# Loading the expert down weights four rows at a time, with the up product's column groups taken in fours

## The chip, the cores and the metric

The kernel runs on one core of a Trainium2 chip. The metric is the device time of one execution in microseconds (us). The kernel before was run three times: 1297.58, 1299.07 and 1299.83 us, so its median is 1299.07 us. Besides, one execution was taken with the hardware profiler.

## The reference, cut to what matters

One layer of a streaming encoder works on 256 tokens of 1024 channels: a token mixer (attention beside a linear recurrence), and then a mixture of 32 experts, of which each token goes to four. The change lies in the experts. For every expert and the tokens sent to it the reference computes

```python
hu = t_pad[tok] @ w_up[e] + b_up[e]                  # w_up[e]: 1024 x 2048
x_glu = jnp.minimum(hu[:, 0::2], SWIGLU_LIMIT)       # even columns
x_lin = jnp.clip(hu[:, 1::2], -SWIGLU_LIMIT, SWIGLU_LIMIT)   # odd columns
act = x_glu * jax.nn.sigmoid(SWIGLU_ALPHA * x_glu) * (x_lin + 1.0)
return act @ w_down[e] + b_down[e]                   # w_down[e]: 1024 x 1024
```

All is float32. The up weights of one expert are 8 MB, the down weights 4 MB, so the 32 experts need 384 MB.

## The kernel before

The token mixer takes the first 270 us or so; the routing follows, and the experts take the rest. The tokens of an expert are cut into items of at most 32 tokens; here there are 53 items for the 32 experts, so that some experts have one item and others two, three or more.

**The ring.** All expert weights pass through `ring`, 22 slots of 128 partitions x 2048 floats (1 MB each). An expert takes 12 slots in six pairs: four pairs of up weights, two pairs of down weights. The six loads of one expert are issued by SyncE in that order (lines 426 to 447, up at L440, down at L443), 2 MB each, one load per pair of slots. A load waits only for the pair of slots to be free: `pair_used`, which TensorE raises when the last item of the expert that held the slots has used them. So the ring holds 1.8 experts, and the loads run ahead of TensorE by as much. Each pair has its own arrival semaphore `w_pair`.

**The layout.** `up_v` (L342) gives a partition two neighbouring rows of the up matrix, which in DRAM are 16 KB in one piece. `down_v` (L343) also gives a partition two neighbouring rows, but a down row is only 4 KB, so this is 8 KB in one piece, and a load of a pair of slots takes two such pieces per partition (q and q + 1), 256 rows apart.

**TensorE.** For each expert there are two loops over its items. The first calls `up`: one item's 32 tokens are the stationary operand (128 x 32), and the 2048 columns of an up row are split into four column groups of 512, which run abreast in the four 32-column strips of the array, so that group c lands in partitions 32c to 32c + 31 of the PSUM tile `hu`. A bf16 product with the bias (L1094) opens the sum, eight rows of slots (k) follow (L1104), and in float32 each matmul is two instructions. The first loop also turns, gathers and transposes the next item's tokens (L973, L965, L1086). VectorE then takes even and odd columns of `hu` apart (L1549, L1550), and ScalarE and VectorE form `act`. A transpose (L1086) puts it into `actT`, where block b and strip q hold the activations whose numbers belong to the down row that slot q has in its half b. The second loop calls `combine` (L1067, adds the previous item's rows into the output) and `down` (L1121): for q in 0 to 3 and b in 0, 1 it multiplies strip q of block b with half b of slot q.

So which activation stands in which strip is fixed by the columns that `up` gives to column group c: 512c to 512c + 511. That is where the order of the up columns and the order of the down rows hang together.

Of the kernel before, what the change touches and what calls it, by code (L numbers as in the profile page):

```python
# [22 lines left out]
P = 128  # L23
D = 1024
KT = D // P
# [4 lines left out]
E = 32  # L30
# [19 lines left out]
PER = 12  # L50
# [9 lines left out]
def hybrid_block(nc, x, c, w_ada, b_ada, g_pre_mix, g_post_mix, w_in, b_in, w_conv, b_conv, w_rg_a, b_rg_a,  # L60
                 w_rg_x, b_rg_x, lru_lambda, attn_sinks, w_br_attn, w_br_lru, w_mix_out, g_pre_moe, g_post_moe,
                 w_router, b_router, w_up, b_up, w_down, b_down, out):
    with ExitStack() as ctx:
# [3 lines left out]
        def sem(name):  # L67
            return ctx.enter_context(nc.semaphore(name))
# [3 lines left out]
        ring = store[:, 0:SLOTS * 2048].rearrange("p (s n) -> p s n", s=SLOTS)  # L72
# [114 lines left out]
        bsel = sp_t[:, :, :].rearrange("p a k -> p (a k)")[0:3 * E, 0:CAP // 2].bitcast(BF16)  # L187
# [8 lines left out]
        b_up_parts = mod_mul[0:3 * E, 1:3, :].rearrange("p a b -> p (a b)").bitcast(BF16)  # L196
# [105 lines left out]
        w_pair = [sem(f"w_pair{k}") for k in range(SLOTS // 2)]  # L302
# [37 lines left out]
        square_v = {n: w.rearrange("l (k p) (c n) -> (l c) p k n", p=P, c=2)  # L340
                    for n, w in (("attn", w_br_attn), ("lru", w_br_lru), ("mix", w_mix_out))}
        up_v = w_up.rearrange("l e (k p a) f -> (l e) p k (a f)", p=P, a=2)  # L342
        down_v = w_down.rearrange("l e (q p a) f -> (l e) p q (a f)", p=P, a=2)  # L343
        row = lambda v: v.rearrange("l (k p) -> (l k) p", p=P)

        def loads():
# [25 lines left out]
        def used_before(n):  # L372

            return n - sum(a < n for a in ADA_LATE)
# [6 lines left out]
        def slot_of(p, j):  # L381

            return (PER * p + j) % SLOTS, (PER * p + j) // SLOTS

        def pair_at(k):

            return ring[:, k:k + 2, :].rearrange("p a f -> p (a f)")
# [9 lines left out]
        @block.sync  # L397
        def _(sp):
            sp.dma_start(c_col[:, :], c.rearrange("b (p k) -> (b p) k", k=KT)).then_inc(c_in, 16)
            sp.dma_start(x_tok[:, :, :], x_v).then_inc(x_in, 16)  # L400
            for n, (dst, src) in enumerate(plan):
                if n >= BAYS:
                    held_by = n - BAYS
                    if held_by not in ADA_LATE:
                        sp.wait_ge(load_used, used_before(held_by) + 1)
                    elif ADA_LATE.index(held_by) % 4 == 3:
                        sp.wait_ge(mod_done, ADA_LATE.index(held_by) // 4 + 1)
                    else:
                        sp.wait_ge(ada_used, ADA_LATE.index(held_by) - ADA_LATE.index(held_by) // 4 + 1)
                sp.dma_start(dst, src).then_inc(bay_in[n % BAYS], 16)  # L410

            sp.wait_ge(hg_ready, 1)
            for k in (8, 10):
                sp.dma_start(ring[:, k:k + 2, :], down_v[0, :, k - 8:k - 6, :]).then_inc(w_pair[k // 2], 16)
            for n in range(L_LRU, L_END):
                sp.wait_ge(load_used, used_before(n) + 1)
                k = 2 * (n % BAYS)
                sp.dma_start(pair_at(k), up_v[0, :, k // 2, :]).then_inc(w_pair[k // 2], 16)
            sp.wait_ge(x1_ready, 2 * TH)
            sp.dma_start(out_v, x_tok[:, :, :]).then_inc(x1_kept, 16)  # L420
            sp.wait_ge(tab_ready, 1)
            items_then = None
            for p in range(1, E):
                items_before, items_then = items_then, sp.value_load(tab[0:1, p:p + 1], min_val=1, max_val=ITEMS - 2)
                e = sp.value_load(tab[0:1, p + T_ID:p + T_ID + 1], min_val=1, max_val=E - 1)
                for j in range(0, PER, 2):
                    k, used = slot_of(p, j)
                    if used:
                        held_by, held_as = divmod(PER * p + j - SLOTS, PER)
                        sp.wait_ge(pair_used[held_as // 2], items_then if held_by == p - 1 else items_before)  # L430
                    elif k == 12:
                        sp.wait_ge(sel_ready, 1)
                    elif k == 18:
                        sp.wait_ge(x1_kept, 16)
                        sp.wait_ge(gateT_ready, 1)
                    elif k == 20:
                        sp.wait_ge(posT_done, 2)
                    if j < KT:
                        src = up_v[bass.ds(e, 1), :, j // 2, :].rearrange("e p f -> (e p) f")
                        sp.dma_start(pair_at(k), src).then_inc(w_pair[k // 2], 16)  # L440
                    elif p < E - 1 or j < PER - 2:
                        src = down_v[bass.ds(e, 1), :, j - KT:j - KT + 2, :].rearrange("e p q f -> (e p) q f")
                        sp.dma_start(ring[:, k:k + 2, :], src).then_inc(w_pair[k // 2], 16)  # L443
                    else:
                        for q in range(2):
                            src = down_v[bass.ds(e, 1), :, 2 + q, :].rearrange("e p f -> (e p) f")
                            sp.dma_start(ring[:, k + q, :], src).then_inc(w_last if q else w_pair[k // 2], 16)
            sp.wait_ge(down_done, items_then)
            sp.dma_start(x1, out_v).then_inc(x1_back, 16)
# [309 lines left out]
        def _(pe):  # L759
# [121 lines left out]
            for t in range(T_END):  # L881
# [5 lines left out]
                j = (t - T_S) // 2  # L887
# [54 lines left out]
            for h in range(TH):  # L942
                if h == 1:
                    pe.wait_ge(spread_copied, 6)
                for cc in range(2):
                    w = bay[(L_MIX + cc) % BAYS].rearrange("p (k n) -> p k n", k=KT)
                    for k in range(KT):
                        ins = pe.matmul(bank[2 * h + cc][:, :], glT[:, k, P * h:P * h + P], w[:, k, :],  # L948
                                        start=(k == 0), stop=(k == KT - 1))
# [6 lines left out]
            hu, dn = bank[4], bank[6]  # L956
# [32 lines left out]
            for h in range(TH):  # L989
# [6 lines left out]
                for k in range(KT):  # L996
                    if k == 0:
                        pe.wait_ge(u2T_ready, h + 1)
                    elif k == 4:
                        if h == 0:  # L1000
# [3 lines left out]
                                    start=(k == 0), stop=(k == KT - 1))  # L1004
# [78 lines left out]
            def turn_act(i):  # L1083
                pe.wait_ge(act_ready, i + 2)
                for b in range(2):
                    ins = pe.transpose(act_turned[:, P * b:P * b + P], act_sb[:, P * b:P * b + P], ident[:, :])  # L1086
                ins.then_inc(actT_done, 1)

            def up(i, first, p):

                pe.wait_ge(bsel_ready, p + 1)
                pe.wait_ge(xg_ready, i + 1)
                for c in range(4):
                    pe.matmul(hu[32 * c:32 * c + 32, :], bsel[:, :], b_up_parts[:, 512 * c:512 * c + 512],  # L1094
                              start=True, stop=False, skip_group_check=True, tile_position=(0, 32 * c))
                for k in range(KT):
                    if k == 3:
                        pe.wait_ge(ohgT_ready, first + 1)
                        turn_act(i - 1)
                    at, use = slot_of(p, k)  # L1100
                    if k % 2 == 0:
                        pe.wait_ge(w_pair[at // 2], 16 * use + 16)
                    for c in range(4):
                        ins = pe.matmul(hu[32 * c:32 * c + 32, :], xgT[:, k % 2, k // 2, :],  # L1104
                                        ring[:, at, 512 * c:512 * c + 512], start=False, stop=(k == KT - 1),
                                        skip_group_check=True, tile_position=(0, 32 * c))
                    if k % 2:
                        ins.then_inc(pair_used[k // 2], 1)
# [23 lines left out]
            def spread_gate2(end):  # L1132

                pe.wait_ge(act_ready, end + 1)
                pe.wait_ge(xg_copied, end + 2)
                for to, (at, kept, _) in zip((4, 7), gate2_rows):
                    ins = pe.matmul(bank[to][:, :], ones[at:at + 1, :], kept, start=True, stop=True, tile_position=(at, 0))
                ins.then_inc(gate2_done, 1)
# [6 lines left out]
            for p in range(E):  # L1145
                with pe.Fori(first, end) as i:
                    up(i, first, p)
                    pe.wait_ge(rows_ready, first + 1)
                    turn_gathered(i + 1)
                    gather(i + 2)  # L1150
                    if p < E - 1:
                        following = end_of(p + 1)
                turn_act(end - 1)
                if p == 0:
                    zero_y()
                if p == 1:
                    biases()
                if p == E - 1:
                    spread_gate2(end)
                with pe.Fori(first, end) as i:  # L1160
                    combine(i - 1).then_inc(comb_done, 1)
                    down(i, p)
                    pe.wait_ge(act_stored, end)
                    turn_hot(i + 1)
                first, end = end, following
# [4 lines left out]
        def _(v):  # L1170
# [220 lines left out]
            for _, kept, row2 in gate2_rows:  # L1391
                link(v.tensor_copy(kept, row2))
# [246 lines left out]
```

## Time and profile before

| What | Value |
|---|---|
| median of three runs | 1299.07 us |
| the profiled execution | 1299.56 us |
| its span, first to last instruction | 1297.9 us |
| mean granted TensorE clock | 0.956 |
| TensorE matmuls (PE) | 1125.4 us, 87% of the span |
| VectorE (DVE), ScalarE (ACT), GpSimd (POOL) | 28%, 20%, 4% |
| bytes moved | 468.94 MB, 361 GB/s over the span |
| up loads | 128 of 2048 KB, 36.1 us from issue to landing (median) |
| down loads | 63 of 2048 KB, 33.0 us, and two of 1024 KB |

Times in the rows are us from the first instruction. Between span and time of the execution lie 1.7 us. DMA share is the mean busy share of the 16 DMA engines (a little over 1 where transfers overlap). In the chain of waits a DMA piece begins where the load was issued and ends where it landed; loads of one queue go one after another, so such a piece also holds the loads that were queued before it. PEclk 1.00 is 2.4 GHz, 0.50 is 1.2 GHz.

### The profile page before, as it was taken

The page shows a single profiled execution, that of the slowest core. Times are in us where ns is not written, and L with a number is a line of the kernel's source. Part 1 is how long each engine was busy: PE and PEld are TensorE (multiplying, and loading weights), DVE is VectorE, ACT ScalarE, POOL GpSimd, SP SyncE. Part 2 cuts the span into 40 slices and gives each one's busy share as a digit, 9 for nine tenths or more (in the row PEclk, how much of TensorE's full clock was granted, in tenths as well). Part 3 has the DMA queues.
Part 4 walks back from the last instruction along what each step waited for, and adds up shares of the span by engine and source line. Part 5 has one row for each costly group of instructions (what it writes and reads, how often), then busy time and mean ns, then how long its engine had stood idle before and what let it go on. Part 6 is the DMA issues. An engine that isn't in the chain of part 4 may idle for free.

```text
span 1297.9 us, 27127 instructions
## 1 busy us (share of the span) xinstructions
PE 1125.4 (87%) x10651; PEld 549.8 (42%) x10651; DVE 369.0 (28%) x887; ACT 257.6 (20%) x552; POOL 45.8 (4%) x114
## 2 busy tenths in 40 slices
PE   4999989999999796688999799997696987889996
PEld 1887767875444232132434224342132431324342
DVE  1467677744411121021212012121011210212123
ACT  1216854202111110011111111111011110111112
POOL 3000001023000000000000000000000000000000
PEclk9999999999998998898999999999898998979998
DMA  9976535573799999999999997899999999999996
GB/s 372 329 261 243 211 123 188 178 273 134 313 393 426 424 428 424 425 426 428 416 383 425 424 425 294 362 426 424 423 426 424 426 426 425 425 427 418 376 426 254
DMA packets 60512, 468.94 MB, mean 361 GB/s; under 512 B 5470, under 2 KB 6728, under 8 KB 24568
## 3 DMA queue, kind: packets, MB, share of 16 engines
q1 hardware_dynamic: 57760, 465.59, 87.1%
q10 hardware_dynamic: 2312, 1.72, 0.4%
q8 instruction: 58, 0.95, 0.3%
q0 software_dynamic: 368, 0.57, 0.2%
q14 instruction: 14, 0.11, 0.0%
HBM read 465.76 MB, written 2.10 MB: 360 GB/s over the span
## 4 chain that ended last, share of the span: by engine, by line
PE 60%; DMA 26%; DVE 5%; ACT 3%; SPq 3%; issue 2%; DVEq 0%; ACTq 0%
DMA store<-in_w_up_dram 23%; PE gate_ps L1104 21%; PE bank L1121 11%; PE y_ps L828 8%; PE y_ps L916 4%; PE y_ps L1067 4%; SPq L440 2%; PE y_ps L948 2%; PE bank L965 2%; DMA store<-in_w_in_dram 2%; PE gate_ps L1086 2%; DMA store<-in_w_ada_dram 2%; PE gate_ps L1094 1%; ACT L705 1%; PE bank L973 1%
## 5 line engine op out<-in xcount | busy, mean ns | idle before, releaser
L1104 PE MATMUL gate_ps<-store,mod_add 128*32 128x512 f32 x3392 | 419.7, 632 | 82.0 <-DMA store<-in_w_up_dram 82.0
L1104 PEld LDWEIGHTS gate_ps<-store,mod_add 128*32 128x32 f32 x3392 | 101.4, 112 | 318.7 <-issue 192.1
L1121 PE MATMUL bank<-store,mod_add 128*32 128x256 f32 x3392 | 199.0, 385 | 7.6 <-DMA store<-in_w_down_dram 7.5
L1549 DVE TENSOR_SCALAR mod_add<-gate_ps 128x256 f32<-128x256 f32 x53 | 22.5, 425 | 542.7 <-PE gate_ps L1104 542.7
L828 PE MATMUL y_ps<-store 128*128 128x256 f32 x656 | 148.5, 384 | 2.5 <-PE y_ps L828 1.2
L1121 PEld LDWEIGHTS bank<-store,mod_add 128*32 128x32 f32 x3392 | 104.7, 111 | 94.5 <-issue 21.6
L828 PEld LDWEIGHTS y_ps<-store 128*128 128x128 f32 x656 | 123.9, 192 | 23.7 <-issue 6.9
L705 ACT ACT_TABLE_LOAD x32 | 41.1, 1283 | 380.1 <-PE bank L973 380.1
L1086 PE MATMUL gate_ps<-ident,mod_add 128*128 128x128 f32 x170 | 38.7, 311 | 35.4 <-DVE mod_add L1558 35.4
L710 ACT ACTIVATE bd<-bank 128x256 f32<-128x256 f32 x53 | 20.3, 383 | 246.3 <-PE bank L1121 246.3
L1067 PE MATMUL y_ps<-bd,mod_add 32*128 32x256 f32 x864 | 64.4, 409 | 3.7 <-PE y_ps L1055 0.3
L1574 DVE COPY mod_add<-gate_ps 128x256 f32<-128x256 f32 x53 | 22.5, 425 | 151.1 <-PE y_ps L1067 151.1
L965 PE MATMUL bank<-page_g,soft 128*32 128x256 f32 x880 | 61.0, 397 | 0.4 <-DVE soft L1529 0.4
L1086 PEld LDWEIGHTS gate_ps<-ident,mod_add 128*128 128x128 f32 x170 | 17.6, 145 | 98.3 <-DVE mod_add L1558 50.8
L1067 PEld LDWEIGHTS y_ps<-bd,mod_add 32*128 32x128 f32 x864 | 40.9, 188 | 16.2 <-ACT bd L710 8.2
L705 ACT ACTIVATE mod_add<-mod_add 128x256 f32<-128x256 f32 x53 | 22.1, 417 | 92.2 <-DVE mod_add L1549 91.9
L526 POOL CAST sp_t<-item_sel 96x32 bf16 x31 | 6.4, 206 | 942.6 <-PE gate_ps L1104 942.6
L965 PEld LDWEIGHTS bank<-page_g,soft 128*32 128x32 f32 x880 | 23.5, 112 | 20.8 <-issue 11.0
L973 PEld LDWEIGHTS bank<-ident,mod_add 128*128 128x128 f32 x108 | 11.4, 146 | 49.3 <-issue 49.3
L692 ACT ACTIVATE mod_add<-bank 128x256 f32<-128x256 f32 x55 | 21.1, 383 | 47.3 <-DVE mod_add L1558 43.9
L1558 DVE TENSOR_TENSOR mod_add<-mod_add 128x256 f32<-128x256 f32 x53 | 22.5, 425 | 27.4 <-ACT mod_add L705 26.6
L916 PE MATMUL y_ps<-store 128*128 128x256 f32 x128 | 28.1, 380 | 1.0 <-ACT store L595 0.7
(328 smaller groups left out, 892.6 us busy)
## 6 DMA issues: line engine op xcount, KB each, us to landing
store<-in_w_up_dram SPq DMA_DIRECT2D x128, 2048.0 KB, 36.1
store<-in_w_down_dram SPq DMA_DIRECT2D x63, 2048.0 KB, 33.0
store<-in_w_ada_dram SPq DMA_DIRECT2D x12, 2048.0 KB, 12.7
store<-in_w_in_dram SPq DMA_DIRECT2D x10, 2048.0 KB, 9.5
store<-in_w_br_attn_dram SPq DMA_DIRECT2D x2, 2048.0 KB, 7.7
store<-in_w_br_lru_dram SPq DMA_DIRECT2D x2, 2048.0 KB, 8.0
store<-in_w_mix_out_dram SPq DMA_DIRECT2D x2, 2048.0 KB, 8.3
store<-in_w_down_dram SPq DMA_DIRECT2D x2, 1024.0 KB, 31.1
```

The source lines that it names most:

```text
L440: sp.dma_start(pair_at(k), src).then_inc(w_pair[k // 2], 16)
L705: a.activation(sig, glu, ACT.Sigmoid, scale=ALPHA).then_inc(sig_ready, 1)
L828: ins = pe.matmul(proj[t % 2], w[:, k, :], uT[:, k, :], start=(k == 0), stop=(k == KT - 1))
L916: ins = pe.matmul(proj[q % 2], w[:, k, :], src[:, k, :], start=(k == 0), stop=(k == KT - 1))
L948: ins = pe.matmul(bank[2 * h + cc][:, :], glT[:, k, P * h:P * h + P], w[:, k, :], start=(k == 0), stop=(k == KT - 1))
L965: ins = pe.matmul(gathered[32 * c:32 * c + 32, :], oh[:, h, :], u2[:, h, 256 * c:256 * c + 256], start=(h == 0), stop=(h == TH - 1), tile_ ...
L973: ins = pe.transpose(turned[:, P * b:P * b + P], xg_tok[:, P * b:P * b + P], ident[:, :])
L1067: ins = pe.matmul(y_ps[:, r, 256 * h:256 * h + 256], ohgT[part, P * h:P * h + P], rows[part, :], start=False, stop=False, skip_group_check ...
L1086: ins = pe.transpose(act_turned[:, P * b:P * b + P], act_sb[:, P * b:P * b + P], ident[:, :])
L1104: ins = pe.matmul(hu[32 * c:32 * c + 32, :], xgT[:, k % 2, k // 2, :], ring[:, at, 512 * c:512 * c + 512], start=False, stop=(k == KT - 1) ...
L1121: ins = pe.matmul(dn[32 * r:32 * r + 32, 0:256], actT[:, P * b + 32 * q:P * b + 32 * q + 32], ring[:, at, D * b + 256 * r:D * b + 256 * r ...
L1549: v.tensor_scalar(in_rows(glu), hu_parts[:, 0, :, :], LIMIT, None, ALU.min).then_inc(glu_ready, 1)
```

## The change

A partition now gets four neighbouring down rows, 16 KB in one piece, and a down load of two slots takes one such piece per partition. Slot KT + q then holds, at partition p, the rows 512 (q // 2) + 4p + 2 (q % 2) and the one after it. To give the matching activations to strip q, `up` takes the columns of group c no longer as 512 in a row but as 128 groups of four floats, of which each second group is skipped: groups c = 0 and 1 share the first 1024 columns in turns, c = 2 and 3 the last 1024. The bias product takes its columns in the same way. The order inside `hu`, the activation and the second loop are as before. The number of instructions, of loads and of bytes does not change. The very last pair of the last expert is still loaded in two halves of 8 KB per partition.

```diff
-        down_v = w_down.rearrange("l e (q p a) f -> (l e) p q (a f)", p=P, a=2)
+        down_v = w_down.rearrange("l e (m p a) f -> (l e) p m (a f)", p=P, a=4)
...
             for k in (8, 10):
-                sp.dma_start(ring[:, k:k + 2, :], down_v[0, :, k - 8:k - 6, :]).then_inc(w_pair[k // 2], 16)
+                sp.dma_start(pair_at(k), down_v[0, :, (k - 8) // 2, :]).then_inc(w_pair[k // 2], 16)
...
-                    if j < KT:
-                        src = up_v[bass.ds(e, 1), :, j // 2, :].rearrange("e p f -> (e p) f")
-                        sp.dma_start(pair_at(k), src).then_inc(w_pair[k // 2], 16)
-                    elif p < E - 1 or j < PER - 2:
-                        src = down_v[bass.ds(e, 1), :, j - KT:j - KT + 2, :].rearrange("e p q f -> (e p) q f")
-                        sp.dma_start(ring[:, k:k + 2, :], src).then_inc(w_pair[k // 2], 16)
+                    if p < E - 1 or j < PER - 2:
+                        rows_of = up_v[bass.ds(e, 1), :, j // 2, :] if j < KT else down_v[bass.ds(e, 1), :, (j - KT) // 2, :]
+                        sp.dma_start(pair_at(k), rows_of.rearrange("e p f -> (e p) f")).then_inc(w_pair[k // 2], 16)
                     else:
                         for q in range(2):
-                            src = down_v[bass.ds(e, 1), :, 2 + q, :].rearrange("e p f -> (e p) f")
+                            src = down_v[bass.ds(e, 1), :, 1, 2048 * q:2048 * q + 2048].rearrange("e p f -> (e p) f")
...
+            def in_fours(of, c):
+                half = of[:, D * (c // 2):D * (c // 2) + D]
+                return half.rearrange("p (n r e) -> p n r e", r=2, e=4)[:, :, c % 2, :]
...
-                    pe.matmul(hu[32 * c:32 * c + 32, :], bsel[:, :], b_up_parts[:, 512 * c:512 * c + 512],
+                    pe.matmul(hu[32 * c:32 * c + 32, :], bsel[:, :], in_fours(b_up_parts, c),
...
-                                        ring[:, at, 512 * c:512 * c + 512], start=False, stop=(k == KT - 1),
+                                        in_fours(ring[:, at, :], c), start=False, stop=(k == KT - 1),
```

## Rows read from the trace of the kernel before

**Rows 1.** The page, 40 equal slices: the DMA engines' busy share in tenths.
```profile
DMA  9976535573799999999999997899999999999996
```

**Rows 2.** Stretches: us, engines' busy time (x instructions), PEclk, DMA share, GB/s.
```profile
379.20:380.80 1.60, 1.60 (x36) 1.00 (x32) 0.16 (x1) 0.00 (x0) 0.00 (x0) 1.00 0.20 82
...
646.90:651.90 5.00, 4.87 (x86) 2.76 (x78) 0.98 (x3) 0.80 (x2) 0.00 (x0) 1.00 0.38 161
...
803.40:815.20 11.80, 11.53 (x196) 6.58 (x188) 1.96 (x6) 1.60 (x4) 0.00 (x0) 1.00 0.01 6
...
1199.00:1204.80 5.80, 5.67 (x102) 3.23 (x94) 0.99 (x3) 0.80 (x2) 0.00 (x0) 1.00 0.41 175
```

**Rows 3.** Chain of waits, 560 to 1298: start, us, what; last DMA pieces, last product.
```profile
561.90 35.58 DMA store<-in_w_up_dram
...
712.68 35.96 DMA store<-in_w_up_dram
...
1113.82 36.63 DMA store<-in_w_up_dram
...
1281.56 5.89 PE bank L1121 x64
```

**Rows 4.** Timeline, TensorE, 880 to 960: start, us, what, [idle before <-releaser].
```profile
897.16 3.50 PE L1104 MATMUL gate_ps<-store,mod_add 128*32 128x512 f32 x16 [2.28 <-DMA store<-in_w_up_dram]
...
911.86 1.92 PE L1104 MATMUL gate_ps<-store,mod_add 128*32 128x512 f32 x16 [1.43 <-DMA store<-in_w_up_dram]
921.81 1.93 PE L1121 MATMUL bank<-store,mod_add 128*32 128x256 f32 x32 [1.89 <-DMA store<-in_w_down_dram]
```

**Rows 5.** Stretches as in rows 2: down loads alone (first four), up loads alone (last).
```profile
388.70:396.30 7.60, 6.21 (x45) 3.83 (x38) 1.84 (x5) 2.56 (x5) 0.21 (x1) 0.93 1.01 428
659.20:667.30 8.10, 6.71 (x99) 3.27 (x94) 2.83 (x8) 2.56 (x5) 0.21 (x1) 1.00 1.00 425
821.80:830.50 8.70, 7.31 (x100) 3.39 (x96) 2.82 (x8) 2.56 (x5) 0.21 (x1) 1.00 1.01 427
448.00:455.40 7.40, 6.86 (x68) 2.16 (x72) 2.07 (x6) 2.27 (x4) 0.00 (x0) 1.00 1.01 420
458.00:475.20 17.20, 16.43 (x229) 7.66 (x221) 4.04 (x12) 2.37 (x6) 0.21 (x1) 1.00 1.00 427
```

**Rows 6.** Chain of waits: an item's up product (x24, x40); one product undivided.
```profile
653.31 2.58 PE gate_ps L1104 x24
...
656.25 4.43 PE gate_ps L1104 x40
...
283.98 27.68 PE y_ps L948 x64
```

**Rows 7.** VectorE by source line: duration ns min/median/max; L1549 skips in PSUM, L1574 not.
```profile
L1549 DVE TENSOR_SCALAR mod_add<-gate_ps x53: 424/425/425, 344.1 to 1275.3; 128x256 f32<-128x256 f32 x53
...
L1574 DVE COPY mod_add<-gate_ps x53: 424/425/426, 367.8 to 1281.7; 128x256 f32<-128x256 f32 x53
```

**Rows 8.** Chain of waits: passes of first loop, second loop, and experts of one item.
```profile
603.82 2.58 PE gate_ps L1104 x24
...
613.12 2.58 PE gate_ps L1104 x24
...
642.20 0.39 ACT bd L710
...
647.44 0.39 ACT bd L710
...
1206.26 2.58 PE gate_ps L1104 x24
...
1222.19 2.58 PE gate_ps L1104 x24
```

**Rows 9.** SyncE by source line: issue time, ns min/median/max, of up and down loads.
```profile
L440 SPq DMA_DIRECT2D store<-in_w_up_dram x124: 332/346/12134, 333.5 to 1235.9; - x124
...
L443 SPq DMA_DIRECT2D store<-in_w_down_dram x61: 378/384/6389, 336.8 to 1237.6; - x61
```

## The prediction

> **What bounds the kernel now.** I first read the page's line of slices for the DMA engines [rows 1]. From about the twelfth slice on, some 340 us into the span, it stands at 9 or more almost throughout: the expert stage streams weights nearly without a pause. It is not busy all the time, though, and where it pauses decides what a faster stream is worth. So next I went through the stretches for the pauses [rows 2]. There are four: at 379 to 381, at 647 to 652, at 803 to 815 and at 1199 to 1205, where the DMA share drops to 0.20, 0.38, 0.01 and 0.41. In all four TensorE is busy nearly all the time. Some experts with several items stand one behind the other there, the ring is full, and the stream stops until TensorE gives slots back. Each such pause makes the stream start anew at a time that TensorE sets, and what the stream had gained before it is lost unless TensorE itself had been waiting for it.
>
> The third view is the chain of waits [rows 3]. Its DMA pieces say when TensorE last waited for weights. The piece issued at 561.90 lands 35.58 us later, at 597.5; that of 712.68 at 748.6; that of 1113.82 at 1150.5. Between 597.5 and the restart at 652, between 748.6 and the restart at 815, and from 1150.5 to the last product at 1281.56, there is no DMA piece in the chain: TensorE sets the pace. Before each of the three landings the stream does, without a break since its last restart. So I divide the stage thus:
> - bound by the stream: 381 to 597.5 (216 us), 652 to 748.6 (97 us), 815 to 1150.5 (335 us), together 648 us;
> - bound by TensorE: 597.5 to 652 (54 us), 748.6 to 815 (67 us), 1150.5 to the end of the last down product, 1281.56 + 5.89 = 1287.5 (137 us), together 258 us. [rows 2, 3]
>
> **What the longer pieces are worth.** How long a 2 MB load takes in the full stream is read where TensorE waits for each pair and starts the moment it lands [rows 4]. It starts on an up pair at 897.16 and, three up loads later, on another at 911.86: 14.70 / 3 = 4.90 us for an up load, which moves 16 KB pieces. Its next such start is on the second down pair, at 921.81: two down loads in 9.95 us, or 4.975 us each, in 8 KB pieces. The difference is 0.075 us per load of equal bytes. The stretches agree: 420 GB/s in a stretch of down loads alone, 427 in one of up loads alone [rows 5], which for 2.097 MB is 4.99 against 4.91 us. After the change a down load has the pieces of an up load, so I take 0.075 us off each.
>
> Not every down load has this excess. In the three stretches right behind a restart the down loads run at 428, 425 and 427 GB/s in their 8 KB pieces the first three of [rows 5], as fast as up loads, so there I take nothing off.
>
> The number of down loads on the path follows from the time of one expert in the stream, 4 x 4.90 + 2 x 4.975 = 29.55 us. The 216, 97 and 335 us hold 7.3, 3.3 and 11.3 experts; with whole pairs of down loads that is 14, 6 and 22 loads. In each stretch the first pair is the one behind the restart, so 12 + 4 + 20 = 36 loads remain. 36 x 0.075 = **2.7 us**. As bounds: nothing, if the excess doesn't belong to the piece, and 63 x 0.075 = 4.7 us, if every down load of the stage counted, which the chain denies: in the 258 us that TensorE sets, an earlier landing only makes the pauses longer.
>
> A page of the Trainium skill speaks against any gain: "DMA: Bandwidth & Descriptors", section "Where 436 GB/s comes from", says that for transfers between HBM and SBUF the HBM side, about 358 GB/s per core, is what binds. By that bytes alone would count and the sum would be 0. Rows 5 show 420 to 428 GB/s, so on this run that limit doesn't hold.
>
> **What the reading in fours costs.** An item's up product has 64 matmul instructions, 2.58 + 4.43 = 7.01 us [rows 6], and after the change each of them reads its moving operand in groups of four floats, leaving out as many between. Instructions, columns and PSUM writes are as many as before. The trace has no matmul that reads this way, so I bound it. From below zero: the same columns still have to be streamed, and nothing is saved. From above a doubling, as if the floats left out were read too: 7.01 us per item. The nearest rows are on VectorE: L1549 takes every fourth float of `hu` and takes 425 ns, L1574 takes as many floats in a row and takes 425 ns too [rows 7]. They are rows of another engine and of PSUM, but the nearest. A second row says that the reading of the moving operand has something to spare: an undivided product with 512 columns takes 27.68 / 64 = 0.43 us the last of [rows 6], and four column groups abreast, which read four times as much, take 4.43 / 10 = 0.44 us for a set of four. I take zero, and keep the doubling for the range. The bias product, L1094, is four matmuls of the same number of columns and goes with it.
>
> "SBUF — State Buffer" of the Trainium skill, section "Specifications (TRN2)", says that SBUF has 16-byte lines and that each crossing to a new line costs, unless a line is hit at least twice. A group of four floats that begins on a line hits it four times, as reading in a row does, and by that the cost is zero; if the groups lay across two lines each it would not be. No row of this trace shows it.
>
> **What costs nothing.** SyncE issues as many loads in the same order with the same waits. A down load takes it 384 ns to issue, an up load 346 [rows 9]; it issues some 36 us ahead of the landing [rows 3], so this is hidden, and without that cover it would be 0.04 us at each of four restarts. No wait is added, and nothing is moved past another instruction. VectorE and ScalarE find in `hu` what they found before. The last pair keeps its halves of 8 KB.
>
> **The sum.** 2.7 us less. The profiled execution took 1299.56 us, of which 1297.9 are the span, so it would take 1296.9. It lies 0.5 above the median of 1299.07; against that I forecast **1296.4 us**.
>
> **The rivals.** *The excess stays (B).* The 0.075 us might belong to the place in the stream and not to the piece. For this speak the three pairs behind a restart, which run at full rate in 8 KB pieces. Against it speaks that up loads in the same full stream stay at 4.90, so that a crowded queue alone doesn't slow a load; twice as many pieces per load, each with a little more cost in a crowded queue, fits both. The time would be that of before, 1299.1.
>
> *The up product gets slower (C).* This is the one on the other side. Place: L1104 in the first loop. An item's pass of the first loop takes 613.12 - 603.82 = 9.30 us and of the second 647.44 - 642.20 = 5.24, so 14.54 for an item more; an expert of one item takes 1222.19 - 1206.26 = 15.93 [rows 8]. The up product is 44 to 48% of that, so some 119 of the 258 us that TensorE sets. Each 1% on it costs 1.2 us, and from 2.3% on it eats the whole gain. At 10% it costs 11.9 - 2.7: 1308 us. Over the stage TensorE needs 32 x 15.93 + 21 x 14.54 = 815 us; from the first activation to the last, 344.1 to 1275.3 [rows 7], it has 931, in which it needs 815 - 16 = 799. The 132 us between are its slack. A doubling adds 53 x 7.01 = 372 us, of which 132 are hidden: 1539 us, with TensorE as the bound throughout, which begins at some 36%.
>
> *More than the forecast (D).* If the restarts gave way to fewer pauses, or the landings before 1150 let later experts begin early, up to 4.7 us: 1294.4. The chain speaks against it.
>
> **How the numbers follow.** A measurement of this kernel can tell about 0.2%, here 2.6 us, from no change, so the forecast lies on this very edge. I give the forecast 0.62, B 0.14, C 0.18, D 0.06. The forecast's own range, 0.05 to 0.08 us per load and some disagreement between executions (the three differ by 2.3 us), is 1295.3 to 1297.6; of its 0.62 I put 0.36 beyond 0.2% and 0.26 within. D adds 0.06 to faster. B is within, and 0.05 of C (under some 4%). Faster 0.42, same 0.45, slower 0.13. For the range I leave out the lower part of D and the part of C beyond 5%, so 1295.0 to 1302.0, with about 0.15 outside; the doubling lies outside too, since I give it little.
>
> **What would show each step.** The gain: in a full stretch the down loads at some 427 GB/s instead of 420, and TensorE's starts over two down loads 9.80 us apart instead of 9.95. The reading: an item's up product at 2.58 and 4.43 us as before; with C the two grow, and the DMA share drops in more stretches than four. The place: the chain still has landings near 597, 748 and 1150, and the pauses at 647, 803 and 1199 begin earlier by more than they end. The forecast would be wrong if the down stretches stay at 420, if L1104 gets longer by over 2%, or if TensorE, ahead by less than 3 us, meets its lower clock at other places: products right behind a wait take 3.50 us in one place and 1.92 in another [rows 4].

## The result, and the profile after

The changed kernel takes 1292.17 us by the median of 20 runs (1289.71 to 1296.92); the kernel before, run beside it and counted with the first three, takes 1295.72 us (20 runs, 1293.22 to 1304.89). The ratio is 0.9967, with a 95% interval of 0.9955 to 0.9979: faster by 2.7 to 5.8 us. The forecast of 1296.4 us and its range, which began at 1295.0, lie above the measured time. The direction was right, the time was not.

The profiled execution of the changed kernel took 1291.99 us, 1290.3 of them its span. Its page gives the DMA engines' slices and the count of packets:

```profile
DMA  9966535573899999999999997799999999999997
...
DMA packets 52448, 468.94 MB, mean 363 GB/s; under 512 B 5470, under 2 KB 6728, under 8 KB 24568
```

The same line of the page of the kernel before:

```profile
DMA packets 60512, 468.94 MB, mean 361 GB/s; under 512 B 5470, under 2 KB 6728, under 8 KB 24568
```

The bytes are equal to the last digit shown, and 8064 packets are gone: 63 down loads x 128 partitions, each with one piece in place of two. The slices answer to [rows 1]: still full from the twelfth on.

The changed kernel's stretches around the four pauses (columns as in rows 2):

```profile
379.00:382.00 3.00, 3.00 (x61) 1.79 (x60) 0.98 (x4) 0.00 (x0) 0.00 (x0) 1.00 0.04 16
642.00:653.00 11.00, 10.87 (x168) 5.30 (x160) 1.64 (x5) 1.18 (x3) 0.00 (x0) 1.00 0.88 355
803.00:816.00 13.00, 12.73 (x202) 6.83 (x198) 2.19 (x7) 1.98 (x5) 0.00 (x0) 1.00 0.17 48
1195.00:1207.00 12.00, 11.87 (x154) 5.08 (x150) 1.21 (x4) 1.18 (x3) 0.00 (x0) 1.00 0.78 307
```

All four are still there, with TensorE busy as in [rows 2]. Its chain of waits, with the pieces that answer to [rows 3] and [rows 6]:

```profile
560.45 36.85 DMA store<-in_w_up_dram
...
650.84 2.58 PE gate_ps L1105 x24
...
653.78 4.43 PE gate_ps L1105 x40
...
710.24 35.45 DMA store<-in_w_up_dram
...
1109.89 37.38 DMA store<-in_w_up_dram
...
1276.24 3.63 PE bank L1122 x64
```

The same three landings close the stretches that the stream sets: 597.30, 745.69 and 1147.27, against 597.48, 748.64 and 1150.45. The up product takes 2.58 and 4.43 us as before. The last down product ends at 1279.87 instead of 1287.45, 7.6 us earlier.

TensorE's timeline of the changed kernel where it waits for every pair (columns as in rows 4):

```profile
910.12 3.64 PE L1105 MATMUL gate_ps<-store,mod_add 128*32 128x512 f32 x16 [2.39 <-DMA store<-in_w_up_dram]
...
924.80 1.92 PE L1105 MATMUL gate_ps<-store,mod_add 128*32 128x512 f32 x16 [2.22 <-DMA store<-in_w_up_dram]
929.68 1.93 PE L1105 MATMUL gate_ps<-store,mod_add 128*32 128x512 f32 x8 [2.96 <-DMA store<-in_w_up_dram]
```

Between 910.12 and 924.80 lie two down loads and one up load, 14.68 / 3 = 4.89 us each, and the next up load takes 4.88. A down load now costs what an up load costs; before, these three took 9.95 + 4.90 = 14.85 [rows 4]. Taken over all pairs in the full stream by the DMA records' landings, a down load went from 4.971 to 4.896 us, and an up load stayed at 4.896.

**Where the 7.6 us come from.** The landings above and SyncE's restarts cut the span into what the stream sets and what TensorE sets. The restarts are SyncE's first issues after its long waits, by its timeline, in the changed kernel:

```profile
648.60 0.33 SPq L440 DMA_DIRECT2D store<-in_w_up_dram  x1
...
812.94 0.33 SPq L440 DMA_DIRECT2D store<-in_w_up_dram  x1
```

and in the kernel before:

```profile
651.08 0.33 SPq L440 DMA_DIRECT2D store<-in_w_up_dram  x1
...
814.32 0.33 SPq L440 DMA_DIRECT2D store<-in_w_up_dram  x1
```

| Stretch | set by | before | after | difference |
|---|---|---|---|---|
| to the first landing | stream | 597.48 | 597.30 | -0.18 |
| landing to restart | TensorE | 53.60 | 51.30 | -2.30 |
| restart to second landing | stream | 97.56 | 97.09 | -0.47 |
| landing to restart | TensorE | 65.68 | 67.25 | +1.57 |
| restart to third landing | stream | 336.13 | 334.33 | -1.80 |
| landing to the end of the last product | TensorE | 137.00 | 132.60 | -4.40 |

The stream gives 2.45 us in these rows. In the first stretch its gain is partly hidden, since it had begun later in this execution: the DMA share was 0.04 at 379 to 382, where the kernel before has

```profile
379.00:382.00 3.00, 3.00 (x54) 1.57 (x46) 0.59 (x2) 0.22 (x1) 0.00 (x0) 1.00 0.64 158
```

Counted in each stretch from the landing of the first load issued behind its restart (issued at 380.18 before and 381.09 after for the first stretch) to the landing that closes it, over 14, 6 and 22 down loads, the stream gains 1.02 + 0.45 + 1.66 = 3.1 us. The table's other 5.1 us (-2.30 + 1.57 - 4.40) lie where TensorE sets the pace, and there the two kernels have the same instructions. Two views say what differs. TensorE's timeline right behind the landings, before:

```profile
597.52 3.64 PE L1104 MATMUL gate_ps<-store,mod_add 128*32 128x512 f32 x16 [1.78 <-DMA store<-in_w_up_dram]
...
603.64 2.75 PE L1104 MATMUL gate_ps<-store,mod_add 128*32 128x512 f32 x24
...
748.69 1.92 PE L1104 MATMUL gate_ps<-store,mod_add 128*32 128x512 f32 x16 [1.51 <-DMA store<-in_w_up_dram]
...
752.36 2.75 PE L1104 MATMUL gate_ps<-store,mod_add 128*32 128x512 f32 x24
...
1150.50 3.64 PE L1104 MATMUL gate_ps<-store,mod_add 128*32 128x512 f32 x16 [1.76 <-DMA store<-in_w_up_dram]
...
1156.61 2.75 PE L1104 MATMUL gate_ps<-store,mod_add 128*32 128x512 f32 x24
...
1279.08 2.48 PE L1067 MATMUL y_ps<-bd,mod_add 32*128 32x256 f32 x14
1281.49 5.90 PE L1121 MATMUL bank<-store,mod_add 128*32 128x256 f32 x64
```

and after:

```profile
597.34 1.92 PE L1105 MATMUL gate_ps<-store,mod_add 128*32 128x512 f32 x16 [1.63 <-DMA store<-in_w_up_dram]
...
601.12 2.75 PE L1105 MATMUL gate_ps<-store,mod_add 128*32 128x512 f32 x24
...
745.73 3.42 PE L1105 MATMUL gate_ps<-store,mod_add 128*32 128x512 f32 x16 [2.44 <-DMA store<-in_w_up_dram]
...
750.92 2.75 PE L1105 MATMUL gate_ps<-store,mod_add 128*32 128x512 f32 x24
...
1147.32 2.87 PE L1105 MATMUL gate_ps<-store,mod_add 128*32 128x512 f32 x16 [2.97 <-DMA store<-in_w_up_dram]
...
1152.25 2.75 PE L1105 MATMUL gate_ps<-store,mod_add 128*32 128x512 f32 x24
...
1274.84 1.40 PE L1064 MATMUL y_ps<-bd,mod_add 32*128 32x256 f32 x14
1276.17 3.66 PE L1122 MATMUL bank<-store,mod_add 128*32 128x256 f32 x64
```

The same sixteen instructions take 3.64 us at one landing and 1.92 at the next. From the first landing's product to the next group of 24 it is 6.12 us before and 3.78 after, which is the -2.30 of the table; from the second's 3.67 before and 5.19 after, which is the +1.57. From the third's it is 6.11 before and 4.93 after, 1.18 us less; the fourteen matmuls of `combine` just ahead of the last product take 2.48 and 1.40, 1.08 less; the last product takes 5.90 and 3.66, 2.24 less. These three are the -4.40, within 0.1 us. The stretches show the clock, first before, at the first landing and in the last product:

```profile
594.00:604.00 10.00, 8.22 (x53) 1.91 (x47) 1.73 (x5) 1.70 (x2) 0.00 (x0) 0.53 1.00 416
...
1282.00:1284.00 2.00, 2.00 (x24) 0.90 (x20) 1.84 (x5) 0.00 (x0) 0.00 (x0) 0.50 0.41 158
```

then after, at the first landing:

```profile
594.00:604.00 10.00, 8.12 (x76) 2.19 (x68) 2.07 (x6) 2.08 (x3) 0.00 (x0) 0.94 1.00 424
```

A granted clock of 0.50 is the level of 1.2 GHz, and the last product took 5.90 us there against 3.66. So this pair of executions differs by 1.2 to 2.3 us at each of the three landings and by 3.3 us at the end, not always in favour of the same kernel. The experiments had to say whether the change has a part in this.

### The profile page after: what moved, and what is told of

Read it like the earlier page. It is cut to its first block, busy times and chain, and to the rows that moved or that the text cites. A ratio compares the mean times of both kernels' runs of the same rounds, so it can differ in the third digit from the quotient of the medians.

```text
span 1290.3 us, 27127 instructions
## 1 busy us (share of the span) xinstructions
PE 1122.5 (87%) x10651; PEld 547.5 (42%) x10651; DVE 369.3 (29%) x887; ACT 257.9 (20%) x552; POOL 45.9 (4%) x114
## 4 chain that ended last, share of the span: by engine, by line
PE 63%; DMA 26%; DVE 5%; ACT 4%; issue 2%; SPq 0%; DVEq 0%; ACTq 0%
DMA store<-in_w_up_dram 24%; PE gate_ps L1105 22%; PE bank L1122 12%; PE y_ps L825 9%; PE y_ps L913 4%; PE y_ps L1064 4%; PE y_ps L945 2%; DMA store<-in_w_ada_dram 2%; PE gate_ps L1083 2%; PE bank L962 2%; ACT L702 1%; PE gate_ps L1095 1%; PE bank L970 1%; DVE mod_add L1559 1%; ACT mod_add L702 1%
```

## Experiments

The ratios stand to runs of the kernel before on the same chip (median 1296.41 us in 29 runs for the first four kernels below; 1296.51 in 19 for the first pair with added matmuls, the down loads in 2 KB pieces and the every-second-float kernel; 1296.94 in 18 for the second pair and the up loads). A ratio is taken over all runs and can lie a little off the quotient of the medians.

**The loads alone.** The changed kernel, with the up columns in a row again:

```diff
-                    pe.matmul(hu[32 * c:32 * c + 32, :], bsel[:, :], in_fours(b_up_parts, c),
+                    pe.matmul(hu[32 * c:32 * c + 32, :], bsel[:, :], b_up_parts[:, 512 * c:512 * c + 512],
...
-                                        in_fours(ring[:, at, :], c), start=False, stop=(k == KT - 1),
+                                        ring[:, at, 512 * c:512 * c + 512], start=False, stop=(k == KT - 1),
```

> The down loads in 16 KB pieces as after the change, but the up product takes its columns 512 in a row as before, so each activation meets the wrong down row. Theory of the pieces (a down load costs 0.075 us less because it has half as many pieces): all of the gain is here, 3 to 4.5 us less than before, ratio 0.9965 to 0.998, and down loads at 4.90 us each. Rival, the reading in fours helps (TensorE's part): about 2.7 us less here, ratio 0.998, and the rest of the measured 0.9967 is missing. Rival, the excess belongs to the place in the stream: 1.000.

Measured: 1292.50 us, ratio 0.998 (0.9966 to 0.9995). The down load takes 4.896 us. The loads alone are faster, and by the medians as fast as the whole change. The ratio of 0.998 would also fit the rival that the fours help; the next run speaks against that.

**The reading in fours alone.** The kernel before, with `in_fours` in the two matmuls of `up` and the loads as they were:

```diff
-                                        ring[:, at, 512 * c:512 * c + 512], start=False, stop=(k == KT - 1),
+                                        in_fours(ring[:, at, :], c), start=False, stop=(k == KT - 1),
```

> The up product in fours as after the change, but the down loads in 8 KB pieces as before, so each activation meets the wrong down row. Theory of the pieces, reading in fours costs nothing: ratio 1.000 within 0.0012, up product 2.58 + 4.43 us an item, matmul median 592 ns. Rival, it costs: each 1% on the up product gives 1.2 us, and the median goes over 592 ns. Rival, it helps: 0.999, 1.3 to 1.6 us less.

Measured: 1298.09 us, ratio 1.0016 (0.9999 to 1.0033), not told apart from no change. The matmul itself is seen more sharply by its source line in this run (duration ns min/median/max):

```profile
L1108 PE MATMUL gate_ps<-store,mod_add x3392: 589/592/1063, 337.5 to 1274.4; 128*32 128x512 f32 x200
```

and in the kernel before:

```profile
L1104 PE MATMUL gate_ps<-store,mod_add x3392: 590/592/1063, 336.5 to 1274.6; 128*32 128x512 f32 x200
```

The 3392 matmuls have the same median; the reading in fours costs nothing.

**The down loads in 4 KB pieces.** The other direction: a load of the kernel before takes four single rows per partition, 128 rows apart. VectorE's view of `hu` follows, so that everything is computed:

```diff
-        down_v = w_down.rearrange("l e (q p a) f -> (l e) p q (a f)", p=P, a=2)
+        down_v = w_down.rearrange("l e (q p) f -> (l e) p q f", p=P)
...
-                         src = down_v[bass.ds(e, 1), :, j - KT:j - KT + 2, :].rearrange("e p q f -> (e p) q f")
+                         src = down_v[bass.ds(e, 1), :, 2 * (j - KT):2 * (j - KT) + 4, :].rearrange("e p q f -> (e p) q f")
...
-            hu_parts = bank[4].rearrange("p (n a two) -> p two a n", a=2, two=2)
+            hu_parts = bank[4].rearrange("p (a n two) -> p two a n", a=2, two=2)
```

> The opposite edit to before: down loads in 4 KB pieces (rows 128 apart), up columns in a row as before, and VectorE takes even and odd columns in halves instead of in pairs, so the result is the reference's. Theory of the pieces: each down load has 16 more pieces per DMA engine than before, at 0.075 us per 8, so 0.15 us more per load; 36 loads on the path give 5.4 us more, ratio 1.0042, and 5.13 us per down load. If all 63 counted: 9.5 us, 1.0073. Rival, the place in the stream: 1.000 and 4.975 us per load.

Measured: 1301.63 us, ratio 1.005 (1.0031 to 1.0068). TensorE's timeline of this run shows two down loads in 10.24 us, 5.12 each:

```profile
916.21 2.76 PE L1108 MATMUL gate_ps<-store,mod_add 128*32 128x512 f32 x16 [3.19 <-DMA store<-in_w_up_dram]
...
926.45 1.93 PE L1125 MATMUL bank<-store,mod_add 128*32 128x256 f32 x32 [1.08 <-DMA store<-in_w_down_dram]
```

Twice as many pieces cost twice the excess: 0.148 us (by the landings 5.119 against 4.971) where the step from 16 to 8 KB is 0.075. The whole is 5.2 us by the medians and 6.5 by the ratio (4.0 to 8.8 by its interval): 35 to 44 such loads, where the three stretches hold 42.

**The changed kernel again**, as it is.

> The changed kernel as it is, on the same chip as the three beside it, for comparison and for a second profile. Theory of the pieces with 36 loads: 0.998; as measured at first: 0.9967, within 0.9955 to 0.9979. In the profile the down loads at 4.90 us. If part of the shorter span of the first profile (7.6 us) was a matter of where TensorE's clock fell, this profile has the same stream but a span that differs by some us.

Measured: 1292.91 us, ratio 0.9972 (0.9959 to 0.9985). But its chain of waits ends thus:

```profile
1276.54 5.32 PE bank L1122 x64
```

The slow last product is in the changed kernel too, and in the run of the loads alone (timeline):

```profile
1277.93 5.43 PE L1122 MATMUL bank<-store,mod_add 128*32 128x256 f32 x64
```

With the fours alone it took 3.66 us, with 4 KB pieces 3.85. It comes and goes from one execution to another, with either kind of down loads. By the landings the stream's stretches here are 3.2 us shorter than before, as in the first profile.

**Four matmuls in TensorE's wait ahead of the last product.** To settle whether the clock at the end carries the difference, both kernels got small matmuls there, whose result nobody reads:

```diff
+            def fill(times):
+                for _ in range(times):
+                    pe.matmul(hu[:, 0:P], ident[:, :], ident[:, :], start=True, stop=True)
...
+                if p == E - 1:
+                    pe.wait_ge(glu_ready, end)
+                    pe.wait_ge(lin_ready, end)
+                    fill(4)
```

> The kernel before, with four small matmuls put into TensorE's wait ahead of the last expert's turned activations, where it stands idle for 1.39 us. The last down product took 5.4 to 5.9 us at the lower clock in the profiles of before, the loads alone and the changed kernel's second one, and 3.6 to 3.7 in the other three. Theory of the clock (executions differ by whether TensorE's clock falls right here): with the wait filled it stays at 2.4 GHz, the stretch from the last landing to the end takes some 10 us in place of 10 to 14, the median falls by about 2 us (ratio 0.9985) and the spread gets narrower. Rival, the fill isn't enough or the clock has nothing to do with it: 1.000.

> The changed kernel with the same four matmuls in the same place. Against the filled kernel before, the theory of the pieces with 36 loads gives 2.7 to 3.2 us less (ratio of the two 0.9975 to 0.998), since the chance of the clock at the end is taken out of both. Rival, the change also spares TensorE time in the stretches that it sets itself: over 4 us less (0.997 or below). Against the kernel before: 0.996 with the clock theory, 0.997 to 0.998 without.

Measured: 1294.85 us, ratio 0.9989 (0.9977 to 1.0001), with the kernel before; 1292.01 us, ratio 0.9967 (0.9952 to 0.9981), with the changed one. The timeline of the former, around the added matmuls:

```profile
1278.25 1.16 PE L1143 MATMUL gate_ps<-ident 128*128 128x128 f32 x8
...
1282.13 3.66 PE L1121 MATMUL bank<-store,mod_add 128*32 128x256 f32 x64
```

Both last products ran in 3.66 us, and 2.8 us stayed between the kernels. The pair was run once more, beside the kernel with 8 KB up loads below:

> The kernel before with the filled wait once more, beside the changed one with it, to narrow the difference of the two with the clock at the end held in both. Theory of the clock: 0.9985 to 0.999 against before, no execution with the last down product at the lower clock.

> The changed kernel with the filled wait once more. Theory of the pieces, 36 to 42 loads at 0.075 us: 2.7 to 3.2 us below the filled kernel before, ratio of the medians 0.9975 to 0.998 (the first pair gave 1292.01 / 1294.85 = 0.9978). Rival, the change spares TensorE time as well: 0.997 or below.

Measured: 1295.85 us, ratio 0.999 (0.9978 to 1.0003), and 1291.89 us, ratio 0.996 (0.9947 to 0.9973). The last products of the two, again 3.66 us (timelines, the kernel before first):

```profile
1279.64 3.66 PE L1121 MATMUL bank<-store,mod_add 128*32 128x256 f32 x64
```

```profile
1277.38 3.66 PE L1122 MATMUL bank<-store,mod_add 128*32 128x256 f32 x64
```

Over both pairs the filled kernel before has a median of 1295.28 us (24 runs), the filled changed one 1292.02 (14 runs): 3.3 us, by the means too (95% interval 2.2 to 4.3, estimated from the spread of these runs), where the stream's stretches gave 3.1 and 3.2. So the clock of the last product isn't where the change gains. The second pair alone, 1291.89 / 1295.85 = 0.9969, lies where its rival, a gain for TensorE as well, had been put; both pairs together, 0.9975, do not. Nor do the added matmuls show a gain: the filled kernel before is not told apart from the kernel before, and the filled changed one has 1292.02 us where the changed one had 1292.17 and 1292.91.

**The down loads in 2 KB pieces.** As with 4 KB, and each row in two halves that lie in different slots:

```diff
-        down_v = w_down.rearrange("l e (q p a) f -> (l e) p q (a f)", p=P, a=2)
+        down_v = w_down.rearrange("l e (q p) (h f) -> (l e) p h q f", p=P, h=2)
...
-                                            ring[:, at, D * b + 256 * r:D * b + 256 * r + 256],
+                                            half_row(at - q % 2 + r // 2, 2 * (q % 2) + b, r % 2),
```

> Down loads in 2 KB pieces (half rows, 128 rows apart; the down product and VectorE take them accordingly, and the result is the reference's). Theory of the pieces: 48 more pieces per DMA engine and load than before, at 0.075 us per 8: 0.45 us more per load, 5.43 us each; 36 loads on the path give 16.2 us more, ratio 1.0125; somewhat more as the stream sets the time in further stretches, up to 63 x 0.45 = 28 us, 1.022. Rival, only a merging of neighbouring rows matters, not the number of pieces: as with 4 KB pieces, 1.005.

Measured: 1319.16 us, ratio 1.0172 (1.015 to 1.0193). Two down loads now take 10.84 us in TensorE's timeline, 5.42 each:

```profile
924.44 3.60 PE L1108 MATMUL gate_ps<-store,mod_add 128*32 128x512 f32 x16 [3.49 <-DMA store<-in_w_up_dram]
...
935.28 1.94 PE L1129 MATMUL bank<-store,mod_add 128*32 128x256 f32 x32 [1.10 <-DMA store<-in_w_down_dram]
```

The cost is 0.0172 x 1296.5 = 22.3 us, more than 42 x 0.448 = 18.8. The chain of waits of this run says why:

```profile
1142.11 28.05 DMA store<-in_w_up_dram
...
1238.97 24.05 DMA store<-in_w_up_dram
...
1286.82 17.46 DMA store<-in_w_down_dram
1304.42 1.97 PE bank L1129 x32
```

The last stretch, which TensorE had set, has gone to the stream: there are DMA pieces up to the last product, so that more loads count. From the third landing to the end of the last product it takes 136.2 us, where the other profiles without a slow last product have 131.2 to 132.8. A part of this may come from a change in the second loop that is not shown above: as each row lies in two slots, the last product waits for both halves of the last pair ahead of q = 2, and no longer of q = 3.

**The up product by every second float.** As with the fours alone, but with one float in place of four, to see whether the grouping matters at all:

```diff
-                return half.rearrange("p (n r e) -> p n r e", r=2, e=4)[:, :, c % 2, :]
+                return half.rearrange("p (n r e) -> p n r e", r=2, e=1)[:, :, c % 2, :]
```

> Loads as before; the up product takes each second float of a half row instead of groups of four (and the bias likewise), so each activation meets the wrong down row. It tells why fours cost nothing. Theory that the reading goes by lines of four floats or that each one costs: twice as many lines, the matmul median well over 592 ns, an up product of 10 us or more an item, time over 1330 us. Rival, TensorE's reading doesn't mind gaps of this size at all: 592 ns and the time of before.

Measured in one run: 1303.07 us. Its source line:

```profile
L1108 PE MATMUL gate_ps<-store,mod_add x3392: 609/612/1064, 337.9 to 1281.5; 128*32 128x512 f32 x200
```

A matmul takes 612 ns instead of 592, 3% more, far from the doubling that had been the upper bound, and neither the 10 us an item nor the unchanged 592 ns that were expected.

**The up loads in 8 KB pieces too.** The down loads stay as before, and an up load takes two single rows per partition, 128 rows apart. ScalarE's copy of the gathered tokens follows their order (L692):

```diff
-        up_v = w_up.rearrange("l e (k p a) f -> (l e) p k (a f)", p=P, a=2)
+        up_v = w_up.rearrange("l e (k p) f -> (l e) p k f", p=P)
...
-                        sp.dma_start(pair_at(k), src).then_inc(w_pair[k // 2], 16)
+                        sp.dma_start(ring[:, k:k + 2, :], src).then_inc(w_pair[k // 2], 16)
...
-bank[7][:, 0:256].rearrange("p (n a) -> p a n", a=2)
+bank[7][:, 0:256].rearrange("p (a n) -> p a n", a=2)
```

> The down loads as before (8 KB pieces), and now the up loads too in 8 KB pieces, from rows 128 apart; ScalarE's copy of the gathered tokens takes its columns in a row to match, so the result is the reference's. It tells whether the excess goes with the piece or with the down loads and their place in the stream. Theory of the pieces: an up load, too, takes 4.975 us in place of 4.90; the stretches that the stream sets hold some 22 experts, so 88 up loads and 6.6 us more, ratio 1.005. Rival, the excess belongs to the down loads' place in the stream: up loads stay at 4.90, ratio 1.000.

Measured: 1302.19 us, ratio 1.005 (1.0032 to 1.0067), which is 6.5 us, or 5.25 by the medians; the three stretches hold twice as many up as down loads, 84 x 0.075 = 6.3. TensorE's timeline has three up loads 4.96 and 4.97 us apart:

```profile
901.32 3.02 PE L1104 MATMUL gate_ps<-store,mod_add 128*32 128x512 f32 x16 [2.34 <-DMA store<-in_w_up_dram]
906.28 1.94 PE L1104 MATMUL gate_ps<-store,mod_add 128*32 128x512 f32 x8 [1.95 <-DMA store<-in_w_up_dram]
911.25 2.39 PE L1104 MATMUL gate_ps<-store,mod_add 128*32 128x512 f32 x16 [0.55 <-DMA store<-in_w_up_dram]
```

In 8 KB pieces an up load costs what a down load in 8 KB pieces costs. The excess belongs to the length of the piece, not to the matrix nor to the place in the order.

## Why the prediction was right in its mechanism and wrong in its time

**The step that failed** stands under "How the numbers follow": "the forecast's own range, 0.05 to 0.08 us per load and some disagreement between executions (the three differ by 2.3 us)". It took the median of three runs, 1299.07, for the level of the kernel before, and their 2.3 us for its spread. With all that were run later there are 86 runs of that kernel, from 1292.19 to 1304.89 us with a median of 1296.46, and only 15 of them are at 1299.07 or above. The three had fallen high, and so had the profiled execution, with its two slow places. From 1296.46 the same 2.7 us would have given 1293.8. Of the 4.2 us between the forecast and the measured 1292.17, 3.35 are the level (1299.07 against 1295.72 in the runs beside) and the rest the size of the gain (3.55 against 2.7). The range's lower end of 1295.0 hung on 1299.07 as well; that three runs agree within 2.3 us had been no bound on the level.

**The sum was a little small.** Of the 36 loads each gained 0.075 us, as written (4.971 to 4.896). But "there I take nothing off", for the pairs behind a restart, was wrong: the six down loads behind the three restarts landed 4.93 to 4.98 us apart before and 4.89 to 4.91 after, 0.07 less each, as elsewhere. They had been read from stretches of 7 to 9 us, where the DMA share and the GB/s are coarse; the changed kernel shows 422 and 428 GB/s in two such stretches that hold the same 16 KB pieces. With them the sum is 42 x 0.075 = 3.2 us, against the 2.7 predicted.

The profiles bear this out whatever the clock did. From the first issue behind each restart to the landing that closes the stretch, the three stretches together take 650.8 to 651.2 us in the four profiles with 8 KB down pieces and 16 KB up pieces (the kernel before, the fours alone, the two filled ones), and 647.6 to 648.2 in the five with 16 KB in both: 3.1 us less.

**What stays open.** The medians differ by 3.55 us in the first comparison, 3.50 in the second; the filled pairs by 3.3; the first ratio alone stands for 4.3, its interval for 2.7 to 5.8. The 0.2 to 1.2 us beyond the stream can't be told from none. A rival for them was not settled: that the change shifts where TensorE's clock is low. From the landing's product to the next group of 24, the three landings together take 14.2 to 15.9 us in those four profiles and 13.5 to 14.1 in those five, but 11.1 with 4 KB pieces and 16.0 with 2 KB; with one execution of each this shows no more than that it varies. That the profiled pair differed by 7.6 us is more than the change: the 5.1 outside the stream's rows are the three landings and the end, all but the second landing at a lower clock before (0.53 against 0.94 around the first, 0.53 against 0.83 around the third), and the last product ran at either clock in the changed kernel as well. What lets it fall in one execution and not in the next was not tried.

**The division by stretches held.** The three landings, the four pauses and the chain are where they were, and the runs with 4 and 8 KB pieces came out, within their intervals, by the loads of those stretches. But that "the pauses at 647, 803 and 1199 begin earlier by more than they end" did not hold: the last landing ahead of them came 0.4, 1.3 and 3.2 us earlier and the next issue 2.5, 1.4 and 4.3. At the first, TensorE had come there sooner at its higher clock.

**The fours cost nothing**, as taken: 592 ns in both, and the range's upper end had no use. "SBUF — State Buffer" of the Trainium skill, section "Specifications (TRN2)", had said so for groups that fill a 16-byte line, and the run agrees. By the same sentence two hits per line would be free as well; every second float hits each line twice and took 612 ns, so there the measurement decides, for a cost of 3%.

**The rivals.** B, that the excess belongs to the place in the stream, is out: 4, 8 and 16 KB pieces, in both matrices, cost by their number at the same place, and the pairs behind a restart are no exception. C, a slower up product, is out by the 592 ns. In the run by every second float the matmul is 3.4% longer; at the prediction's 1.2 us for each 1% that is 4 us, and its one run took 6.6 more, but runs of the kernel before reached 1304.89 us as well, so this says little on the price of a per cent. D's reason, fewer pauses, did not come; all four are there. Its 4.7 us lie inside the ratio's interval, but the stream's stretches gave 3.1.

**The limit that spoke against it.** By the landings a 2 MB load took 4.896, 4.971, 5.119 and 5.419 us in pieces of 16, 8, 4 and 2 KB. Each of the 16 DMA engines has 8, 16, 32 and 64 of them, so a piece costs (5.419 - 4.896) / 56 = 9.3 ns; the single steps give 9.4, 9.3 and 9.4. By the last engine's landing of each load alone it comes to 9.0. Without its eight pieces a load would take, by this line drawn on to zero, 4.896 - 8 x 0.0093 = 4.82 us, or 435 GB/s; that is an estimate. The Trainium skill's "DMA: Bandwidth & Descriptors", section "Where 436 GB/s comes from", gives 435.2 GB/s for the ports of SBUF, and the estimate agrees with that figure; with the 358 GB/s per core of HBM that it lets bind, half a stack's 716, the measured 428 GB/s does not (here one core ran).

## What to carry to other kernels

Where a stretch is bound by a saturated stream, count pieces as well as bytes: here a piece cost 9.3 ns on each DMA engine whatever its length from 2 to 16 KB, so joining pieces is worth 9.3 ns x pieces per engine saved x loads in the stretches that the stream sets, and nothing in the others. Before such a gain of 0.3% is set against a time, take the level from many runs: three differed by 2.3 us here, 86 by 12.7. When two profiles are compared, take off first what equal instructions cost at another clock. And take a load's time from its landings rather than from the GB/s of a stretch that holds one or two loads: 428 GB/s had hidden 4.97 us here.

## What was not expected

- The same products of the same kernel took 3.66 or 5.3 to 5.9 us at the end, and 1.92 to 3.6 us behind a wait, in one execution or another: up to 2 us at a place, in a comparison of 3.5 us.
- Reading every second float of the moving operand costs TensorE 3% (612 against 592 ns) with four column groups abreast, and reading in fours costs nothing.
- The cost of a piece is linear from 2 to 16 KB, with an estimated rest of 435 GB/s; a load in 16 KB pieces is within 1.6% of it (4.82 of 4.90 us).
- In 2 KB pieces the loss was more than the count of loads (22.3 against 18.8 us): the last stretch changed its bound from TensorE to the stream.
